# Decoder step: the first pair's weights are loaded and prepared beside the output projection

### Which function is being tuned?

```python
mix = (g[:, :, 0] * (o_sw @ lw['w_up_sw'])
       + g[:, :, 1] * (o_h @ lw['w_up_hg'])
       + g[:, :, 2] * (o_m @ lw['w_up_mx']))
h = layer_norm(ALPHA * x + mix @ lw['w_o'], lw['ln1_w'], lw['ln1_b'])      # D_MODEL = 1024
ff_gate, ff_up = jnp.split(h @ lw['w_ffn_in'], 2, axis=-1)                 # 2 x 2816 columns
y = layer_norm(ALPHA * h + (jax.nn.silu(ff_gate) * ff_up) @ lw['w_ffn_out'], lw['ln2_w'], lw['ln2_b'])
```

### What does the change do?

The loads of the first two pairs are issued in the midst of the output projection's weight loads. The first pair's combines and splits are placed behind tiles 4 to 7 of half 0 of the output projection, its remaining two low parts behind half 0's last tile and half 1's variance. The second pair's first steps move ahead of the first product. Half 0's norm is done in parts of four, two and two tiles instead of four and four, a table load moves to the last tile, half 1's norm is done in one part, and ScalarE's copies of the input sums become steps of their own.

```diff
+PREPARING = ("pair_hi", "combine", "pair_lo")
+EARLY_PAIR_STEPS = [("combine", which, 1) for which in ("S1", "S2", "S3", "S4")] + \
+    [(what, which, 1) for what in ("pair_hi", "pair_lo") for which in ("S1", "A0")]
...
-                  if q or what not in ("pair_hi", "combine", "pair_lo")]
+                  if q > 1 or (what, which, q) not in EARLY_PAIR_STEPS and (q or what not in PREPARING)]
...
-    extras = {(KT - 2, 1): [("parts", 1, 0), ("var", 1, 0)], (KT - 3, 1): [("norm", 1, 0, 0)],
-              (KT - 4, 1): [("norm", 1, 0, 1), ("table", "exp_and_others")]}
+    extras = {(KT - 2, 1): [("pair_lo", "S24", 0), ("parts", 1, 0), ("var", 1, 0)], (KT - 3, 1): [("norm", 1, 0, 0, 4)],
+              (KT - 4, 1): [("norm", 1, 0, 4, 6)], (KT - 5, 1): [("norm", 1, 0, 6, 8)],
+              (1, 1): [("table", "exp_and_others")]}
+    behind = {(4, 0): [("combine", "S1", 0)],
+              (5, 0): [("pair_hi", "A0", 0), ("combine", "S3", 0), ("combine", "S2", 0), ("pair_hi", "S1", 0)],
+              (6, 0): [("combine", "S4", 0), ("pair_lo", "S1", 0), ("pair_hi", "S24", 0), ("pair_hi", "A1", 0)], (KT - 1, 0): [("pair_lo", "A0", 0)]}
     for c, half in halves_order(O_TAIL):
...
         out(("o", c, half), extras=extras.get((c, half), ()))
+        steps += behind.get((c, half), ())
         summed()
         pending.append(mean(1, O_TAIL, half, c))
 
     first = ffn_order(0)
     summed()
     steps += out(first[0], late="lo", extras=[("center", 1, 1)])
-    steps += [("table", "natural_log_exp_and_others"), ("parts", 1, 1), ("combine", "S1", 0), ("combine", "S3", 0),
-              ("combine", "S2", 0), ("combine", "S4", 0), ("var", 1, 1), ("norm", 1, 1, 0)]
+    steps += [("table", "natural_log_exp_and_others"), ("parts", 1, 1), ("pair_lo", "A1", 0),
+              ("combine", "S1", 1), ("combine", "S3", 1), ("var", 1, 1), ("norm", 1, 1, 0, 8)]
     late = [out(first[1], late="all")]
-    steps += [("norm", 1, 1, 1), ("pair_hi", "A0", 0)]
+    steps.append(("x_sums", 0))
     late.append(out(first[2], late="all"))
-    steps.append(("x_sums", 0))
     out(first[3])
+    steps.append(("x_sums", 1))
     steps += late[0]
-    steps += [("x_sums", 1), ("pair_hi", "S1", 0), ("x_sum_lo", 0)]
+    steps += [("x_sum_hi", 0), ("x_sum_hi", 1), ("x_sum_lo", 0)]
     out(first[4])
     steps += late[1]
-    steps += [("x_sums", 2), ("pair_hi", "S24", 0), ("pair_lo", "S1", 0), ("pair_lo", "A0", 0)]
+    steps.append(("x_sums", 2))
     out(first[5])
-    steps += [("pair_lo", "S24", 0), ("pair_hi", "A1", 0)]
+    steps += [("x_sum_hi", 2), ("x_sums", 3), ("x_sum_hi", 3), ("pair_hi", "S1", 1), ("pair_hi", "A0", 1)]
     second = ffn_order(1)
     out(second[0])
-    steps.append(("x_sums", 3))
+    steps.append(("x_sum_lo", 1))
     out(second[1])
-    steps += [("x_sum_lo", 1), ("x_sum_lo", 2), ("pair_lo", "A1", 0), ("x_sum_lo", 3)]
+    steps += [("x_sum_lo", 2), ("combine", "S2", 1), ("pair_lo", "S1", 1), ("combine", "S4", 1), ("pair_lo", "A0", 1),
+              ("x_sum_lo", 3)]
     steps += pair_steps()
...
-         (("fg", 0, 0), 3): ("mean", 1), (("fu", 0, 0), 3): ("parts", 1), (("fu", 0, 0), 6): ("var", 1)}
+         (("fg", 0, 0), 2): ("mean", 1), (("fu", 0, 0), 3): ("parts", 1), (("fu", 0, 0), 6): ("var", 1)}
...
+            w_ffn = a["w_ffn_in"].rearrange("(k p) n -> p k n", p=P)
             for u in range(UNIT2):
                 if u >= NRAW:
                     unit_used(sp, u - NRAW)
                 for dst, src in unit_source(u):
                     sp.dma_start(dst, src).then_inc(raw_in[u % NRAW], 16)
-            w_ffn = a["w_ffn_in"].rearrange("(k p) n -> p k n", p=P)
-            sp.wait_ge(mix_split, 2 * KT)
-            for q in range(PAIRS):
+                q, part = divmod(u - UNIT_O - 5, 2)
+                if 0 <= q < 2:
+                    c0 = (FIRST_PAIR + q) * P
+                    if part == 0:
+                        sp.wait_ge(mix_split, 2 * KT)
+                        sp.dma_start(A1[q][:], w_ffn[:, :, FF + c0:FF + c0 + P]).then_inc(up_in[q], 16)
+                    else:
+                        sp.dma_start(A0[q][:], w_ffn[:, :, c0:c0 + P]).then_inc(gate_in[q], 16)
+            for q in range(2, PAIRS):
                 c0 = (FIRST_PAIR + q) * P
                 if q >= 3:
                     product_done(sp, "P4", q - 3)
                 sp.dma_start(A1[q % 3][:], w_ffn[:, :, FF + c0:FF + c0 + P]).then_inc(up_in[q % 3], 16)
-                if q >= 2:
-                    product_done(sp, "P2", q - 2)
+                product_done(sp, "P2", q - 2)
                 sp.dma_start(A0[q % 2][:], w_ffn[:, :, c0:c0 + P]).then_inc(gate_in[q % 2], 16)
...
-                elif what == "x_sums":
+                elif what == "x_sum_hi":
                     i = rest[0]
                     act.wait_ge(x_sum, (1, 5, 9, 13)[i])
                     copy(TSH[:, i], TS[:, i]).then_inc(x_sum_hi, 1)
...
-                    ln, half, part = rest
+                    ln, half, c0, c1 = rest
...
-                    for c in range(4 * part, 4 * part + 4):
+                    for c in range(c0, c1):
```

More of the change, by code:

```diff
@@ L675, in build_decoder_layer @@
         UNIT2 = next(u for u, unit in enumerate(UNITS) if unit[0] == "ffn_out")
+        UNIT_O = next(u for u, unit in enumerate(UNITS) if unit[0] == "w_o")
         att_units = [s[1:] for s in SCHEDULE if s[0] == "A" and s[1] != "h"]
@@ L2424, in _ @@
                 elif what == "norm":
-                    ln, half, part = rest
+                    ln, half, c0, c1 = rest
                     cols = slice(half * TH, half * TH + TH)
-                    if part == 0:
+                    if c0 == 0:
                         dve.wait_ge(ln_rstd, 2 * (ln - 1) + half + 1)
                         saved(dve, "mean", ln, half)
-                    for c in range(4 * part, 4 * part + 4):
+                    for c in range(c0, c1):
                         y = Y[ln][:, c, cols]
@@ L2436, in _ @@
                             norm_lo(half, c - 2)
-                    if part:
+                    if c1 == KT:
                         norm_lo(half, KT - 2)
```

### Where does the old version spend its time?

How to read it: one execution, slowest core, us unless ns; L and a number is a source line. 1 busy time by engine, 2 the same in 40 slices (tenths; PEclk the granted TensorE clock), 3 DMA queues, 4 the chain that set the end, 5 groups by cost and what they waited for, 6 DMA issues and landing times.

```text
span 1060.3 us, 20930 instructions
## 1 busy us (share of the span) xinstructions
PE 1012.5 (95%) x8486; PEld 972.5 (92%) x8486; DVE 700.0 (66%) x1140; ACT 452.4 (43%) x871; POOL 157.4 (15%) x242
## 2 busy tenths in 40 slices
PE   6799999999999999999999999899999999999994
PEld 6799888988999998889999988799999999999994
DVE  5832466346778789746756577988887886632447
ACT  3533455443345555225222256555555455311221
POOL 2613000012055453520000120000000000000004
PEclk9899999999999999999999999999999999999997
DMA  9447211226322221441232444033233242323432
GB/s 279 99 129 240 61 51 51 60 84 201 115 64 76 64 61 48 126 138 60 83 94 85 140 119 120 21 95 105 81 106 94 82 117 77 113 72 95 130 103 92
DMA packets 167454, 106.73 MB, mean 101 GB/s; under 512 B 12072, under 2 KB 161248, under 8 KB 167344
## 3 DMA queue, kind: packets, MB, share of 16 engines
q1 hardware_dynamic: 161584, 85.01, 28.4%
q0 software_dynamic: 5120, 18.03, 5.4%
q10 hardware_dynamic: 656, 2.36, 0.6%
HBM read 99.42 MB, written 6.95 MB: 100 GB/s over the span
## 4 chain that ended last, share of the span: by engine, by line
PE 76%; DVE 13%; issue 3%; ACT 3%; DMA 3%; POOL 1%; SPq 1%; DVEq 0%; POOLq 0%; ACTq 0%
PE bank L879 13%; PE bank L880 12%; PE bank L881 12%; PE bank L995 7%; PE bank L998 7%; PE bank L997 7%; PE bank L952 3%; PE bank L950 3%; PE bank L951 3%; DMA w_raw<-in_w_mem_kv 1%; DMA sample_state<-in_state_in 1%; ACT w_hi L1545 1%; DVE w_lo L792 1%; DVE decay_q L2200 1%; ACT probs L1594 1%
## 5 line engine op out<-in xcount | busy, mean ns | idle before, releaser
L879 PE MATMUL bank<-x_lo,w_hi 128*128 128x288 f32 x864 | 263.2, 305 | 2.0 <-DVE x_lo L2103 1.2
L880 PE MATMUL bank<-x_hi,w_lo 128*128 128x288 f32 x864 | 254.4, 294 | 0.0
L881 PE MATMUL bank<-x_hi,w_hi 128*128 128x288 f32 x864 | 254.3, 294 | 0.0
L879 PEld LDWEIGHTS bank<-x_lo,w_hi 128*128 128x128 f32 x864 | 162.7, 188 | 11.4 <-issue 8.0
L880 PEld LDWEIGHTS bank<-x_hi,w_lo 128*128 128x128 f32 x864 | 162.3, 188 | 0.1
L881 PEld LDWEIGHTS bank<-x_hi,w_hi 128*128 128x128 f32 x864 | 162.0, 188 | 0.0
L792 DVE TENSOR_TENSOR w_lo<-w_raw,w_hi 128x1024 fp32r<-128x1024 f32 x82 | 101.6, 1242 | 65.0 <-ACT w_hi L1545 64.6
L1545 ACT ACTIVATE w_hi<-w_raw 128x1024 fp32r<-128x1024 f32 x88 | 92.5, 1054 | 56.8 <-PE bank L881 34.4
L995 PE MATMUL bank<-x_sum_lo,pair_hi 128*128 128x288 f32 x320 | 94.8, 296 | 6.1 <-issue 3.8
L998 PE MATMUL bank<-x_sum_hi,pair_hi 128*128 128x288 f32 x320 | 94.5, 295 | 0.0
L792 DVE TENSOR_TENSOR w_lo_out<-w_raw_out,w_hi_out 128x1024 fp32r<-128x1024 f32 (+1 forms) x30 | 35.2, 1177 | 70.1 <-ACT w_hi_out L1545 69.9
(11 more groups left out here) (338 smaller groups left out, 2494.5 us busy)
## 6 DMA issues: line engine op xcount, KB each, us to landing
w_raw<-in_w_in SPq DMA_DIRECT2D x46, 512.0 KB, 3.9
up_weights<-in_w_ffn_in SPq DMA_DIRECT2D x20, 512.0 KB, 4.0
gate_weights<-in_w_ffn_in SPq DMA_DIRECT2D x20, 512.0 KB, 5.1
w_raw_out<-in_w_ffn_out SPq DMA_DIRECT2D x20, 512.0 KB, 4.0
w_raw<-in_w_o SPq DMA_DIRECT2D x14, 512.0 KB, 3.8
w_raw<-in_w_mem_kv SPq DMA_DIRECT2D x8, 512.0 KB, 5.5
mem_ring<-in_mem_k_s POOLq DMA_DIRECT2D x8, 512.0 KB, 5.6
mem_ring<-in_mem_v_s POOLq DMA_DIRECT2D x8, 512.0 KB, 4.1
```

Source lines behind the costliest of these rows:

```text
L879: pe.matmul(bank[:, 0:n], wh, lo, start=(i == 0), stop=False)
L880: pe.matmul(bank[:, 0:n], wl, hi, start=False, stop=False)
L881: mm = pe.matmul(bank[:, 0:n], wh, hi, start=False, stop=(i == len(parts) - 1))
```

### How long did it take before?

| | before |
|---|---|
| median of 3 runs | 1063.53 us (1061.6 to 3434.48) |
| profiled execution | 1062.13 us, span 1060.3 us |
| TensorE busy | 1012.5 us (95%) |
| VectorE busy | 700.0 us (66%) |
| ScalarE busy | 452.4 us (43%) |
| DMA | 106.73 MB, mean 101 GB/s |

### What happened to the run time?

Faster: a run takes 0.72% less time than it did.

| | before | after |
|---|---|---|
| median | 1064.15 us of 4 runs (1061.6 to 3434.48) | 1056.06 us of 4 runs (1055.03 to 1056.47) |
| ratio to before | | 0.9928, 95% interval 0.9907 to 0.995 |
| profiled execution | 1062.13 us, span 1060.3 us | 1055.66 us, span 1053.8 us |

What follows compares the result with a forecast made beforehand. The prediction took TensorE to bound the kernel and summed 3 us at half 0's norm and 4 us from 655 to 700 us to about 7 us. From 1063 us before, it forecast 1056 us, range 1050 to 1062.

Steps and rivals of the forecast that it cites:

- The limit: From 620 to 700 us, 113 missing matmul slots, 14.8 us, are the most the change can win; elsewhere TensorE is full.
- The term "3 us": Half 0's norm tiles in parts of four, two and two let the weight split at 630 us pass earlier: about 3 us.
- The term "4 us": From 655 to 700 us about 63 slots (8.2 us) are missing; half is counted as won, 4 us.
- the sum: The gains at half 0's norm and from 655 to 700 us together: 3 + 4, about 7 us.
- TensorE's longest waits: Where VectorE ends the waits, between 620 and 700 us, the longest were said to be for weight splits, 2.7 us in two.
- The way in which it could have ended slower: Four more 512 KB loads hold projection weights back, 2 us each after the first, nothing won: 1069 us; chance of slower 0.02.
- Half 1's norm chain: The chain of half 1's norm stays as long: 2.7 us of combines ahead of it give way to 2.6 us of other work.

### Why the time was right and the reasons only in part

**Main cause.** On balance the kernel became faster because the steps around half 1's norm and the input sums stand in another order: half 1's norm in one part, the first sum right behind it, the second ahead of a weight's low part, ScalarE's copies of the sums as steps of their own, and half 1's mean one step earlier. These five were not run one by one. With that order alone the kernel took 1057.06 us (ratio to before 0.9937, interval 0.9916 to 0.9958), with it and half 0's norm in smaller parts 1055.13 us (0.991, 0.988 to 0.9939), with the whole change 1056.06 us (0.9928, 0.9907 to 0.995). So the moved preparation, with its early loads, added nothing on balance. By itself it is not worthless: with the first pair's preparation moved and nothing else the kernel took 1061.16 us (0.9973, 0.9951 to 0.9994). The traces show where it wins and where it pays. Time between the same matmuls and steps, in us ("all order" has half 0's norm in smaller parts too; "copies later" is the whole change with two copies and one low part of the first pair put behind tile 7's sum):

| stretch | before | whole change | all order, nothing moved | first pair moved, old order | copies later |
|---|---|---|---|---|---|
| projection's first matmul to start of half 1's norm | 68.01 | 69.89 | 65.65 | 70.40 | 67.33 |
| from there to the first pair's first product | 24.60 | 20.27 | 21.38 | 21.57 | 20.28 |
| from there to the first matmul with the last weight matrix | 228.73 | 224.37 | 227.02 | 227.61 | 224.38 |

Behind the start of half 1's norm the order alone wins 4.9 us (as much with half 0's norm left as it was), the moved preparation alone 4.2, and the whole change 8.7. Ahead of it the order alone wins 2.4 us, but the moved preparation costs: 2.4 us by itself, and 4.2 us on top of the order (69.89 against 65.65). That cost takes back all of the 3.8 us that the preparation adds to the order's gain behind it.

How the order wins: before, VectorE waited three times behind half 1's norm for ScalarE, 1.99, 1.53 and 0.50 us, because ScalarE had copies and a table load queued ahead of what VectorE needed, and its second sum ended 9.2 us behind the norm. In the whole change the first sum fills the first gap and the others do not arise, and the 9.2 us became 4.2; with the order alone 0.28 us of such waiting is left. That brings forward the multiply which empties the bank of the first pair's first product. With the order alone the product's wait shrank from 2.74 to 0.95 us and TensorE's clock no longer fell behind it (0.91 before, 1.00 after, from 660 to 680 us); with the whole change the wait went.

**The limit held.** The prediction took the 113 missing matmul slots between 620 and 700 us, 14.8 us, as the most that could be won. The best kernel of the study, at 1053.99 us, won 9.8 us against the 1063.77 us measured beside it.

**What the prediction had right: the moved preparation.** I reckoned that 7.1 us of VectorE's work leaving the stretch would let TensorE go sooner there, by 4 us. Moved alone, the first pair's preparation wins 4.2 us behind the start of half 1's norm. The second pair's early steps were not run alone.

**The step that failed: two terms taken as nothing.** The first is the price of the moved work in its new place, the projection. The prediction allowed there for late loads only; the trace has half 0's mean waiting 2.78 us for a sum behind the first pair's copies, and a granted clock of 0.91 from 600 to 620 us, which makes about 3.6 us at 1.2 GHz in place of 2.4. With two copies and one low part moved behind that sum, the wait fell to 0.67 us, the clock stayed at 1.00, and the kernel took 1053.99 us. The second is the order of half 1's norm and the sums, which the prediction did not count: 4.9 us behind the start of that norm. VectorE's busy share of 18.56 of 20 us hid that its chain had idled 4.0 us on ScalarE just before, from 654.7 to 660.9 us.

**The term "3 us" for half 0's norm.** Alone, the smaller parts and the later table load took 1061.35 us, 2.2 us below before by the medians and 3.1 us by the ratio (0.9971, interval 0.9948 to 0.9995, which is 0.5 to 5.5 us): right in size by itself, and by the trace all of it (2.4 us) is won ahead of half 1's norm. In the whole change it was lost in the price above: up to the start of half 1's norm the change took 1.9 us more than before, not 3 less. Half 1's mean also waits 1.25 us for GpSimd, a wait which shows only where the wait of 2.2 us for the weight split is gone.

**The term "4 us" from 655 to 700 us.** Behind the start of half 1's norm the change won 8.7 us. The prediction had counted half of the missing slots there, which was a guess; from 660 us on none is missing after the change (153 matmuls per 20 us). So the first term was 4.9 us too much and the second 4.7 us too little. That they nearly cancel is luck, and it is why the sum came out.

**A line read wrongly.** The prediction called TensorE's longest waits those for weight splits, 2.7 us in two. The longest was that of 2.74 us ahead of the first product, one of two that make 3.8 us.

**The way in which it could have ended slower.** I named the four extra loads, which would hold the projection's weights back by 2 us each after the first; no row gave the 2 us. With the early loads alone the kernel took 1063.74 us (ratio 0.9991, interval 0.9972 to 1.001) and half 0's mean waited 1.35 us for tile 7's sum. The lateness is real, but no loss stands out of the noise; the larger part of the change's wait comes from the order on ScalarE and VectorE.

**Half 1's norm chain.** The prediction had it as long as before, with 2.7 us of combines replaced by 2.6 us of other work. From the centering's start to the norm's start it took 8.05 us before (639.29 to 647.34) and 7.85 after (641.74 to 649.59): right.

### What carries over to other kernels?

Work moved off a busy engine has two prices, one where it leaves and one where it lands, and both are read between the same two steps before and after: here it won 4.2 us where it left and cost 2.4 to 4.2 us where it landed. Work moved into a stretch that was full needs a place behind whatever closes a chain there, such as the last tile ahead of a mean.

In a stretch where one engine's busy share is high, read its timeline for the short gaps and what ended them before counting what can be moved away: closing four microseconds of gaps by order alone won about as much here (4.9 us, with the clock that no longer fell) as moving seven of work, and cost nothing elsewhere. Where a step puts work on two in-order engines, keep the producer's half early and place the consumer's half on the other engine behind what is needed sooner.

### What was not expected of the hardware?

A stall of the same length did not always lower TensorE's clock. In the kernel before, 2.20 us of waiting for a weight split was followed by 13 matmuls 0.24 us apart, the level of 1.2 GHz (granted clock 0.91 from 620 to 640 us); with only the order around half 1's norm and the sums changed, a wait of 2.19 us at the same place was followed by matmuls 0.13 us apart, at 2.4 GHz (granted clock 1.00):

```profile
632.19 0.58 PE L879 MATMUL bank<-mix_lo,w_hi 128*128 128x288 f32 x1 [2.20 <-DVE w_lo L792]
632.56 0.45 PE L880 MATMUL bank<-mix_hi,w_lo 128*128 128x288 f32 x1
632.80 0.45 PE L881 MATMUL bank<-mix_hi,w_hi 128*128 128x288 f32 x1
```

```profile
631.83 0.37 PE L879 MATMUL bank<-mix_lo,w_hi 128*128 128x288 f32 x1 [2.19 <-DVE w_lo L792]
632.03 0.29 PE L880 MATMUL bank<-mix_hi,w_lo 128*128 128x288 f32 x1
632.16 0.30 PE L881 MATMUL bank<-mix_hi,w_hi 128*128 128x288 f32 x1
```

At 0.11 us more for each, the 13 matmuls cost some 1.4 us. Such a fall makes a wait of two microseconds dearer by more than half in one trace and not in the other; why it came in one only is not shown.

GpSimd's sum of tiles took 0.80 us alone, and two in a row took 3.52 us in the kernel after while VectorE made low parts of weights. They took 3.54 us in the kernel before too, where half 1's mean did not wait for them: with the wait for the weight split gone, TensorE comes to the mean earlier and now waits for the end of these sums. The Trainium skill, GPSIMD Engine Reference, section 8 (Key points), says that GpSimd shares its SBUF interfaces with VectorE and contends with its instructions that have two SBUF inputs. The trace agrees: the low parts read two tiles of SBUF.

A table load on ScalarE took 1.28 us, and the copy behind it began at once (628.43 and 629.73 us in the kernel before). The Trainium skill, ScalarE: Activation LUTs, section "What ACT_TABLE_LOAD costs", gives 1283 ns and a drain of about 1380 ns more; the first agrees, of the second this trace shows nothing.
